# Two more stream places, shorter rings in the second norm, and filling products around the own norms of a decoder layer

### What is the reference?

```python
def reference(x, c, ...):                        # x (1, 512, 1024) float32, one layer
    mod = jax.nn.silu(c) @ w_ada + b_ada
    sh1, sc1, gt1, sh2, sc2, gt2, sh3, sc3, gt3 = jnp.split(mod, 9, axis=-1)
    u = modulate(h, g_ffn1, sh1, sc1)            # rms_norm(h, g) * (1 + scale) + shift
    h = h + 0.5 * gt1 * swiglu(u, w1_gate, w1_up, w1_down)       # D_FF = 2816
    u = modulate(h, g_mix, sh2, sc2)
    h = h + gt2 * hybrid_mixer(u, w_in, ...)     # compressed, selected, window and sliding attention
    u = modulate(h, g_ffn2, sh3, sc3)
    h = h + 0.5 * gt3 * swiglu(u, w2_gate, w2_up, w2_down)
    return rms_norm(h, g_final)
```

### What does the change do?

The pool of stream places grows from 14 to 16. The two new ones lie at 206 and 214 KB, in room that the descriptor scratch held, whose size is now set to 1024; the stream's first two blocks go there, issued in group GLAST - 1 of the first FFN. The second norm's buffers hold half rows (256 tokens) instead of whole ones and lie at 124 to 129 KB, so that places 6 and 7 (106 to 122 KB) no longer wait for that norm. TensorE multiplies the identity by itself in the waits of the own norms: 2 products ahead of the turned rows, 7 ahead of the sum, 3 ahead of the broadcast, 3 behind the third norm. In the first norm VectorE waits for the power on GpSimd ahead of its second adaLN row. The own norms share their semaphores.

```diff
+OWN_WARM = (7, 3, 3)
-SLOTS = 14
+SLOTS = 16
+EARLY = [14, 15]
+DMA_SCRATCH = 1024
-PLACE, FREED_BY = list(range(8)) + [8, 9], [0] * 10
+PLACE, FREED_BY = EARLY + list(range(10)), [0] * (len(EARLY) + 10)
 for _u in range(len(STREAM)):
     if _u == len(Q):
         PLACE += [10, 11, 12, 13]
...
-    k.norm2 = norm_buffers(k, 2, sq=142, total=122, xn=(124, 126, 128), u32=(110, 112, 118), ss=(2, 6), bc=(3, 7))
+    k.norm2 = norm_buffers(k, 2, sq=142, total=122, xn=(124, 125, 126), u32=(127, 128, 129), ss=(2, 6), bc=(3, 7))
...
-              for j, kb in enumerate((74, 82, 90, 98, 58, 66, 106, 114, 150, 182, 158, 190, 166, 174))]
+              for j, kb in enumerate((74, 82, 90, 98, 58, 66, 106, 114, 150, 182, 158, 190, 166, 174, 206, 214))]
...
-def norm_xn(k, s, eng, builder, rms, t, half=None):
-    if t >= 3:
-        eng.wait_ge(s.s_u32, (half or 0) * DT + t - 2)
-    cols = tokens_of(half)
-    builder.tensor_tensor(s.xn[t % 3][:, cols], k.hT[:, t, cols], rms, ALU.mult).then_inc(s.s_xn, 1)
+def norm_xn(k, s, eng, builder, rms, t, half):
+    i, cols = half * DT + t, tokens_of(half)
+    if i >= 3:
+        eng.wait_ge(s.s_u32, i - 2)
+    builder.tensor_tensor(s.xn[i % 3][:, :], k.hT[:, t, cols], rms, ALU.mult).then_inc(s.s_xn, 1)
...
+                    elif g == GLAST - 1:
+                        for i in range(len(EARLY)):
+                            load_place(i)
                     load_dn(g)
-                for i, name in enumerate(STREAM):
+                for i in range(len(EARLY), len(STREAM)):
                     j = PLACE[i]
                     if FREED_BY[i]:
                         sp.wait_ge(s_used, FREED_BY[i])
-                    elif j == 0:
+                    elif j == 1:
                         sp.wait_ge(s_up[1], GROUPS)
...
-                    elif j == 6:
-                        sp.wait_ge(n2.s_ul, 2 * DT)
-                        sp.wait_ge(s_uo, DT)
...
                 norm_mean(k, bank_ss1[:, 0:QT], k.mean[:, :], s_chain1)
+                dve.wait_ge(s_rstd1, 1)
                 ada(1)
...
-                def own_norm(o):
+                def own_norm(n):
+                    keep_busy(OWN_WARM[0])
                     for t in range(DT):
                         if t % QT == 0:
-                            pe.wait_ge(o.s_sq, t // QT + 1)
+                            pe.wait_ge(s_own_sq, 2 * (n - 1) + t // QT + 1)
                         mm = M(bank[1][0:OWN, 0:1], k.sq[:, t], k.ones[:, :], start=(t == 0), stop=(t == DT - 1))
-                    mm.then_inc(o.s_ss, 1)
-                    pe.wait_ge(o.s_rstd, 1)
+                    mm.then_inc(s_own_ss, 1)
+                    keep_busy(OWN_WARM[1])
+                    pe.wait_ge(s_own_rstd, n)
...
+                keep_busy(2)
                 turn_rows(s_o_out, s_oT)
-                own_norm(n3)
+                own_norm(1)
+                keep_busy(OWN_WARM[2])
...
                 turn_rows(s_d2_out, s_d2T)
-                own_norm(n4)
+                own_norm(2)
...
-    nc = bacc.Bacc("TRN2", target_bir_lowering=False, num_devices=CORES)
+    nc = bacc.Bacc("TRN2", target_bir_lowering=False, num_devices=CORES,
+                   dynamic_dma_scratch_size=DMA_SCRATCH)
```

More of the change, by code:

```diff
@@ L260, in norm_buffers @@
     s.sum = at(f"sq_sum{n}", [P, T], F32, total)
-    s.xn = [at(f"xn{n}_{j}", [P, T], F32, kb) for j, kb in enumerate(xn)]
-    s.u32 = [at(f"u32_{n}_{j}", [P, T], F32, kb) for j, kb in enumerate(u32)]
+    s.xn = [at(f"xn{n}_{j}", [P, HT], F32, kb) for j, kb in enumerate(xn)]
+    s.u32 = [at(f"u32_{n}_{j}", [P, HT], F32, kb) for j, kb in enumerate(u32)]
     s.s_sq, s.s_sum, s.s_sqmm, s.s_chain = (k.sem(f"n{n}_{x}") for x in ("sq", "sum", "sqmm", "chain"))
@@ L327, in norm_power, with norm_low, norm_scalar_modulate @@
     k.nc.gpsimd.tensor_tensor(rstd, mean, k.minus_half[0:parts, 0:cols], ALU.pow).then_inc(done, 1)
-def norm_xn(k, s, eng, builder, rms, t, half=None):
-    if t >= 3:
-        eng.wait_ge(s.s_u32, (half or 0) * DT + t - 2)
-    cols = tokens_of(half)
-    builder.tensor_tensor(s.xn[t % 3][:, cols], k.hT[:, t, cols], rms, ALU.mult).then_inc(s.s_xn, 1)
[L337 to L340, removed]
+def norm_xn(k, s, eng, builder, rms, t, half):
[3 more added lines that the diff above has]
+    builder.tensor_tensor(s.xn[i % 3][:, :], k.hT[:, t, cols], rms, ALU.mult).then_inc(s.s_xn, 1)
+def norm_low(k, s, eng, builder, t, half):
+    i, cols = half * DT + t, tokens_of(half)
+    eng.wait_ge(s.s_u32, i + 1)
+    builder.tensor_tensor(k.ul[:, t, cols], s.u32[i % 3][:, :], k.uh[:, t, cols].bitcast(F32), ALU.subtract)\
         .then_inc(s.s_ul, 1)
[L344 to L347, removed]
+def norm_scalar_modulate(k, s, act, A, B, t, half):
+    i, cols = half * DT + t, tokens_of(half)
+    act.wait_ge(s.s_xn, i + 1)
+    k.nc.scalar.activation(k.uh[:, t, cols], s.xn[i % 3][:, :], ACT.Identity, bias=B[:, t:t + 1],
                            scale=A[:, t:t + 1]).then_inc(s.s_uh, 1)
-    if t >= 3:
-        act.wait_ge(s.s_ul, h * DT + t - 2)
-    k.nc.scalar.activation(s.u32[t % 3][:, cols], s.xn[t % 3][:, cols], ACT.Identity, bias=B[:, t:t + 1],
+    if i >= 3:
+        act.wait_ge(s.s_ul, i - 2)
+    k.nc.scalar.activation(s.u32[i % 3][:, :], s.xn[i % 3][:, :], ACT.Identity, bias=B[:, t:t + 1],
                            scale=A[:, t:t + 1]).then_inc(s.s_u32, 1)
@@ L417, in build @@
         s_store = S("out_stored")
[L419 to L425, removed]
+        s_own_sq, s_own_ss, s_own_mean, s_own_rstd, s_own_bc, s_own_u = (
+            S(f"own_{x}") for x in ("sq", "ss", "mean", "rstd", "bc", "u"))
         item = {name: i for i, name in enumerate(STREAM)}
@@ L526, in load_dn, with load_place @@
                             .then_inc((s_raw_dn1 if g == 1 else s_raw_dn)[s], 16)
+                def load_place(i):
+                    j = PLACE[i]
+                    sp.dma_start(k.slot[j][:, :], a.stream[i]).then_inc(s_slot[j], 16)
                 for part in range(DT // X_TILES):
@@ L584, in _ @@
                         sp.wait_ge(s_v, QT)
-                    sp.dma_start(k.slot[j][:, :], a.stream[i]).then_inc(s_slot[j], 16)
+                    load_place(i)
                 sp.wait_ge(s_h3, 3)
@@ L617, in _ @@
                     pool.wait_ge(n2.s_u32, DT + t + 1)
-                    G.tensor_copy(k.uo[:, t], n2.u32[t % 3][:, OWN0:T]).then_inc(s_uo, 1)
+                    G.tensor_copy(k.uo[:, t], n2.u32[(DT + t) % 3][:, OWN0 - HT:]).then_inc(s_uo, 1)
                 wide = lambda x: x.unsqueeze(2).to_broadcast([P, DT, OWN])
                 pool.wait_ge(s_h2, 2)
-                G.tensor_tensor(k.hg[:, :, :], k.ho[:, :, :], wide(k.gain[:, 2]), ALU.mult).then_inc(n3.s_u, 1)
-                norm_power(k, pool, k.mean[0:OWN, 0:1], k.rstd[0:OWN, 0:1], n3.s_chain, 1, n3.s_rstd)
+                G.tensor_tensor(k.hg[:, :, :], k.ho[:, :, :], wide(k.gain[:, 2]), ALU.mult).then_inc(s_own_u, 1)
+                norm_power(k, pool, k.mean[0:OWN, 0:1], k.rstd[0:OWN, 0:1], s_own_mean, 1, s_own_rstd)
                 pool.wait_ge(s_h3, 2)
                 G.tensor_tensor(k.hg[:, :, :], k.ho[:, :, :], wide(k.vec[:, V_G + 3 * DT:V_G + 4 * DT]), ALU.mult)\
-                    .then_inc(n4.s_u, 1)
-                norm_power(k, pool, k.mean[0:OWN, 0:1], k.rstd[0:OWN, 0:1], n4.s_chain, 1, n4.s_rstd)
+                    .then_inc(s_own_u, 1)
+                norm_power(k, pool, k.mean[0:OWN, 0:1], k.rstd[0:OWN, 0:1], s_own_mean, 2, s_own_rstd)
             @block.scalar
@@ L822, in _, with own_squares @@
                 rows_out(OUT[-1], s_o_out)
-                def own_squares(o, h_done):
+                def own_squares(h_done):
                     for h in range(2):
@@ L827, in own_squares @@
                         tiles = slice(h * QT, (h + 1) * QT)
-                        A.activation(k.sq[:, tiles], k.ho[:, tiles], ACT.Square).then_inc(o.s_sq, 1)
-                own_squares(n3, s_h2)
+                        A.activation(k.sq[:, tiles], k.ho[:, tiles], ACT.Square).then_inc(s_own_sq, 1)
+                own_squares(s_h2)
                 A.activation(k.warm[:, :], k.ones[:, :], ACT.Silu)
@@ L843, in _ @@
                 rows_out(STREAM[-1], s_d2_out)
-                own_squares(n4, s_h3)
+                own_squares(s_h3)
             @block.vector
@@ L1158, in add_turned, with own_rstd @@
                             ins.then_inc(done, 1)
[L1160 to L1163, removed]
+                def own_rstd(n):
+                    dve.wait_ge(s_own_ss, n)
+                    norm_mean(k, bank[1][0:OWN, 0:1], k.mean[0:OWN, 0:1], s_own_mean)
+                    dve.wait_ge(s_own_bc, n)
                 dve.wait_ge(s_ho, 1)
                 add_turned(bank[0][:, :], k.gate[:, 1], s_oT, s_h2)
-                own_rstd(n3)
+                own_rstd(1)
                 rms = bank[7][:, 0:OWN].unsqueeze(1).to_broadcast([P, DT, OWN])
-                dve.wait_ge(n3.s_u, 1)
```

(31 more changed lines are left out.)

### What did one profiled run look like?

One profiled execution on the slowest core, in us unless ns is written; L12 is line 12 of the kernel. 1 busy time (PEld: TensorE's weight loads), 2 busy tenths in 40 slices (PEclk: granted clock), 3 DMA queues, 4 the chain that ended last, 5 costly groups with the idle time before them and its releaser, 6 DMA issues.

```text
span 588.8 us, 6957 instructions; the slowest of 8 cores (580.6 to 588.8 us)
## 1 busy us (share of the span) xinstructions
PE 566.4 (96%) x2852; PEld 417.3 (71%) x2852; DVE 328.2 (56%) x529; ACT 179.3 (30%) x276; POOL 24.0 (4%) x32
## 2 busy tenths in 40 slices
PE   6899999999999999999999999999999998799995
PEld 4888888887888878888888888899696442333332
DVE  2798894797576685666576774775406511200001
ACT  4332631223123212323223251476117760110011
POOL 0100000000000000000000000433000000100001
PEclk9999999999999999999999999999999999888887
DMA  8999839575667669292754421351799999999990
GB/s 220 332 336 326 295 129 298 188 215 214 194 225 242 232 233 303 72 321 108 214 214 175 147 107 72 151 198 82 234 333 344 345 347 345 333 334 345 345 339 18
DMA packets 28433, 139.90 MB, mean 238 GB/s; under 512 B 4337, under 2 KB 4721, under 8 KB 18418
## 3 DMA queue, kind: packets, MB, share of 16 engines
q1 hardware_dynamic: 28112, 139.34, 69.8%
q10 hardware_dynamic: 290, 0.13, 0.1%
HBM read 139.19 MB, written 0.26 MB: 237 GB/s over the span
## 4 chain that ended last, share of the span: by engine, by line
PE 85%; DMA 5%; DVE 4%; ACT 3%; issue 1%; POOL 1%; POOLq 0%; ACTq 0%; DVEq 0%
PE bank L1200 30%; PE bank L1362 17%; PE bank L1219 16%; PE bank L1285 7%; PE bank L1327 4%; DMA f_raw_gu<-in_gu 3%; PE bank L1355 2%; PE bank L1237 2%; DMA identF<-in_ident 1%; PE bank L1251 1%; PE bank L1299 1%; PE bank L1467 1%; DVE minus_max L1095 1%; ACT f_hi_gu L358 1%; DVE h_own L1155 1%
## 5 line engine op out<-in xcount | busy, mean ns | idle before, releaser
L1200 PE MATMUL bank<-u_hi,f_hi_gu 128*128 128x512 f32 x288 | 112.0, 389 | 0.0
L1200 PE MATMUL bank<-u_hi,f_lo_gu 128*128 128x512 f32 x288 | 112.0, 389 | 0.0
L1200 PE MATMUL bank<-u_lo,f_hi_gu 128*128 128x512 f32 x288 | 112.0, 389 | 0.0
L1362 PE MATMUL bank<-stream_slot,u_own 128*64 128x512 f32 (+1 forms) x288 | 69.7, 639 | 1.0 <-DVE u_own L1174 1.0
L914 DVE SCALAR_TENSOR_TENSOR hT<-bank,gate,hT 128x512 f32<-128x512 f32 x80 | 57.3, 746 | 23.6 <-PE bank L1219 23.6
L1200 PEld LDWEIGHTS bank<-u_hi,f_hi_gu 128*128 128x128 f32 x288 | 54.1, 188 | 11.3
L1200 PEld LDWEIGHTS bank<-u_lo,f_hi_gu 128*128 128x128 f32 x288 | 54.1, 188 | 11.2
L1200 PEld LDWEIGHTS bank<-u_hi,f_lo_gu 128*128 128x128 f32 x288 | 54.1, 188 | 11.2
L1219 PE MATMUL bank<-f_hid_hi,f_hi_dn 128*128 128x512 f32 x144 | 56.5, 392 | 1.6 <-DVE hT L914 1.5
L1219 PE MATMUL bank<-f_hid_lo,f_hi_dn 128*128 128x512 f32 x144 | 56.1, 389 | 0.0
L1219 PE MATMUL bank<-f_hid_hi,f_lo_dn 128*128 128x512 f32 x144 | 56.0, 389 | 0.0
(11 more groups left out here) (237 smaller groups left out, 774.6 us busy)
## 6 DMA issues: line engine op xcount, KB each, us to landing
stream_slot<-in_stream SPq DMA_DIRECT2D x57, 1024.0 KB, 14.7
ada_ring<-in_w_ada SPq DMA_DIRECT2D x36, 512.0 KB, 11.6
ada_extra<-in_w_ada SPq DMA_DIRECT2D x36, 512.0 KB, 11.8
f_raw_gu<-in_gu SPq DMA_DIRECT2D x18, 1024.0 KB, 7.4
f_raw_dn<-in_dn SPq DMA_DIRECT2D x18, 512.0 KB, 6.1
f_raw_first<-in_gu_first SPq DMA_DIRECT2D x8, 512.0 KB, 16.7
hT<-in_xT SPq DMA_DIRECT2D x4, 512.0 KB, 8.2
k_w_raw<-in_wk SPq DMA_DIRECT2D x1, 1536.0 KB, 10.3
```

Source lines behind the costliest of these rows:

```text
L1200: mm = M(out, w, x, start=(kt == 0 and j == 0), stop=(kt == DT - 1 and j == 2))
L1362: mm = M(out[h * OWN:(h + 1) * OWN, 0:n], x, w[:, h * n:(h + 1) * n], start=first, stop=last, skip_group_check=True)
```

### What were the times without the change?

| | before |
|---|---|
| time, median of 3 runs | 591.03 us (590.73 to 591.76) |
| the profiled execution's own time | 590.62 us |
| its span on the slowest core (core 2) | 588.8 us |
| spans of cores 0 to 7 | 586.0, 580.6, 588.8, 586.1, 583.5, 587.8, 582.2, 586.6 us |
| granted clock from 520 to 546 us, cores 0 to 7 | 1.00, 1.00, 0.81, 0.81, 1.00, 1.00, 1.00, 1.00 |
| TensorE busy, whole span, core 2 | 566.4 us (96%) |
| moved by DMA | 139.90 MB, mean 238 GB/s |
| chain that ended last, from 370 us: the stream products (L1362) | 45.6% |

### Did it help?

The kernel now needs 1.5% less time.

The changed kernel took 582.8 us (median of 4 runs, 580.66 to 595.13) against 590.88 us of the kernel before on the same chip: a ratio of 0.9851, with a 95% interval of 0.9819 to 0.9884. The run of 595.13 us, in which cores 6 and 7 had a mean clock of 0.955 and 0.957, is left out of the ratio.

A forecast was written before the change was run, and what follows sets the result against it. The prediction took the weight stream to bound the tail from 417 us on, with TensorE having to keep up. Its sum, 591.0 - 12.2 + 2 - 0.7 + 1, gave 581.1 us; it predicted 581 us, range 577 to 588.

The forecast's parts named there:

- four terms of the sum: Whole kernel: 591.0 - 12.2 (stream) + 2 (taken back) - 0.7 (first norm) + 1 (last norm) gives 581.1 us.
- The stream's term: Tail from 417 us on: four blocks brought forward, 4 x 3.06 = 12.2 us of transfer off, about 2 us taken back.
- The 2 us that the forecast took back: Tail: about 2 us lost, as block 32 needs block 16, used up only near 485 us.
- The clock: Second FFN: 33 blocks cost 70 us at 0.81, 58 us at full clock; filling products close most third-norm idle time.
- The start: First norm: rstd on GpSimd took 2.07 us beside a VectorE product; kept apart, 0.7 us won, carried to the end.
- The last norm: Last norm: filling products could cost 1 to 2 us if the clock falls there; 1 us in the sum.
- The named way to the other side: Second FFN: clock stays at 0.81 on some core, filling products only add length, 592.5 us; chance of slower 0.04.

### Why was the prediction right, and where it was not?

The time forecast was 581 us (577 to 588), measured were 582.8 us against 590.88 us; by the ratio, which leaves out one run of the change, that is 1.49% faster. The bound was named rightly: the stream of weight blocks. None of the four terms of the sum came out as forecast, and the total is near in part by luck. The slowest core at full clock (mean granted clock above 0.98) moved from 587.8 to 581.2 us, 6.6 us where the sum had 9.9 us; that the time fell by 8.1 us owes some 1 us to two cores of the kernel before that were slowed by their clock.

**The main cause.** The end of a core at full clock hangs on the landing of the last weight block, and the change moves it: from 181.5 us to 174.9 us behind the start of the key products, with the end some 11 us behind it in both kernels. The two blocks that now go to new places during the first FFN carry this. Added to the kernel before together with the filling products, they took the time from 592.07 us (filling products alone) to 585.74 us and the landing from 183.6 to 177.2 us, 6.4 us for two blocks of 3.06 us. With these two places and neither the filling products nor places 6 and 7 freed, the full-clock cores ended 7.2 us earlier (four cores), of 8.3 us for the whole change beside it; with all of the change but the two places the gain was 1.6 us of 588.0 us, and the kernel took 591.24 us against 593.65 us.

**The stream's term was too large.** The forecast was four blocks of 3.06 us brought forward, 12.2 us, less 2 us. Measured was 6.6 us. The step that failed is that places 6 and 7, freed from the second norm, would be worth their full 6.1 us. The blocks behind them wait for place 8, which only the key products free; the queue waited 21.4 us for it instead of 3.0 us, and the transfers went on 3.6 us later than before. With the second norm's wait put back the full-clock cores still ended 7.1 us earlier than in the kernel before, against 8.0 to 8.4 us without that wait, and the last landing came at 177.2 us against 174.5 to 174.9 us. Freed on top of the filling products, without the two early places, places 6 and 7 moved the landing by 0.9 us (183.6 to 182.7 us). So they are worth 1 to 2.7 us, not 6. The 2 us that the forecast took back were put down to block 32 finding its place late near 485 us; there the DMA share was 0.99 to 1.00, so this reason was wrong. The 3.6 us account for the larger part of the missing 5.6 us; the rest was not traced to one wait. In core 0 the share was 0.84 from 440 to 444 us, where it had been 1.03, but cores 1 and 4 have no such hole (0.98 and 0.99).

**The clock.** The forecast tied a clock of 0.81 in the second FFN to the idle time of the third norm and had the fillers (the filling products) remove it. The runs showed two things. The idle time brings a drop to the 1.2 GHz level (0.50 from 508 to 510 us in one core of the change without fillers), over by 520 us at the latest in that kernel, and the fillers remove it: 5.88 of 6 us busy, clock 1.00. At full clock that is worth little, since TensorE waits for blocks anyway: without fillers the full-clock cores ended 8.4 us earlier than in the kernel before, with them 8.0 and 8.3 us, and the fillers alone gave 1.1 us. The two were not run side by side: the last landing without fillers, 176.9 us against 174.5 to 174.9 us, leaves room for some 2 us. The clock of 0.81 is something else: in a trace of the change it set in with the fillers in place and TensorE busy without a gap, and in the kernel before it came after the clock had been back at 1.00. It took both cores of a pair and stayed to the end of the products. In the profile of the kernel before it had taken cores 2 and 3, and core 2 was the slowest, at 588.8 us; core 5, with no 0.81 in the second FFN, ended at 587.8 us. So about 1 us of the profiled difference is that pair's.

**The start.** The forecast was 0.7 us won in the first norm and carried to the end. The power on GpSimd did shrink, from 1.93 to 2.07 us on the eight cores to 1.02 us, but the gain can't be seen further on: the first product of the FFN came at 22.4 us in the mean of the cores against 22.6 us, and the key products started at 392.2 us against 391.4 us. Second traces of the same kernels have 391.8 and 391.7 us, and the cores of one execution lie some 5 us apart, so neither a gain nor a loss of this size is shown. The step not borne out is that the groups of the first FFN carry it to the end.

**The last norm.** The forecast of 1 us lost there was not met: the end came 11.1 us behind the last landing, against 11.3 to 11.4 us in the kernel before and 11.5 to 11.8 us in the change without fillers.

**The named way to the other side.** It was that the clock stays at 0.81 on some core and TensorE ends as before, at 592.5 us. The clock's part of it came true on another chip: in every run there a pair of cores or more was at a lower clock, and the change took 594.42 us against 596.38 us, ratio 0.9967 (0.9941 to 0.9993). Six blocks then take 12.76 us of products and the chain of the slowest core has no transfer in its tail. It was not slower: such cores ended 2.8 us earlier than in the kernel before, 1.4 us of it with the two early places alone. The gain of this change thus depends on the clock that the chip grants: 1.5% in the first comparison, in whose compared runs of the change every core had a mean clock of 0.995 or more, and 0.3% where a pair does not keep it.

### What carries over to other kernels?

A transfer that is freed earlier is worth its length less the time for which the queue behind it now stands still longer (here 6.1 us less 3.6 us): read which wait the queue meets next before counting blocks. Where a stream and an engine are within a few microseconds of each other, two limits take turns, and removing one is worth what the other leaves; look at every core, because the slowest may be under the other limit. And a reading of the whole program's time on cores with different clocks should be split by clock before parts of a change are set against each other.

### What did the runs show of the hardware?

- The power on GpSimd (128x4) took 2.07 us when a VectorE product with two inputs in SBUF started 0.04 us ahead of it, and 1.02 us with VectorE still. The Trainium skill, GPSIMD Engine Reference, section Specifications, lists the SBUF interfaces as shared with VectorE, with contention where VectorE has two SBUF inputs; the trace agrees with it. Who starts first matters: in core 7 of a second trace of the kernel before the power started 0.50 us ahead of the product, and took 1.02 us too.
- The granted clock has a steady value of 0.81, between the levels of 1.2 and 2.4 GHz. In the kept traces it came over both cores of a pair, between about 480 and 520 us of the span, and held, apart from drops to the 1.2 GHz level, until TensorE's work ended; other pairs of the same execution, also on the same die, kept 1.00 from 520 to 546 us. In the first traces of the kernel before and of the change all cores run products from 100 to 440 us almost without pause (336 us of 340 or more) at 1.00, and from 40 to 60 us beside a DMA share of 0.98 to 1.01, so neither dense products nor full transfers bring it in every execution. What sets it off was not tested. The Trainium skill, TensorE: Matmul & The Clock Gate, Part 1, tells of a peak-current limiter at 13/16 of the clock that takes the whole die once three cores of it run dense matmuls. The value agrees (0.81). The extent agrees only in part: in three executions of 664 to 666 us all four cores of one die had a mean clock of 0.81 to 0.85 over the whole span, but in the kept traces it took pairs, left the other pair of the die at 1.00 in some, and came only in the tail; there the measurement decides.
